# Mixture-of-experts stage: blocks of four 32-row groups in the second layer, first expert weights loaded during routing

**Profile.** The page is one execution under the profiler, slowest core; times in us unless marked ns, Lnnn a source line. Parts: engine busy times, 40 slices in busy tenths (PEclk is TensorE's granted clock), DMA queues, the critical chain, the costliest instruction groups (busy, mean ns, idle before and its releaser), DMA issues. The chain is left out here.

```text
span 2157.9 us, 25227 instructions
## 1 busy us (share of the span) xinstructions
PE 1884.8 (87%) x7456; PEld 893.9 (41%) x7456; DVE 828.5 (38%) x2631; ACT 446.3 (21%) x990; POOL 257.8 (12%) x349
## 2 busy tenths in 40 slices
PE   5999898889999999999939996676769999999996
PEld 1465554444444444444414444343433333333332
DVE  0353332454333333333236424453534434443433
ACT  2245442211111111111112113212111111111111
POOL 2002220011122212112100000122010000000000
PEclk8999999889999999999978899777889999999999
DMA  8033335055999999999967200435079999999992
GB/s 303 15 112 133 141 105 222 20 198 202 375 412 405 405 395 386 398 376 399 373 259 266 89 26 1 162 131 206 20 280 372 394 400 397 388 405 388 386 405 104
DMA packets 130348, 564.11 MB, mean 261 GB/s; under 512 B 24560, under 2 KB 26224, under 8 KB 78320
## 3 DMA queue, kind: packets, MB, share of 16 engines
q1 hardware_dynamic: 110752, 521.38, 60.8%
q0 software_dynamic: 19536, 41.98, 5.1%
HBM read 561.62 MB, written 30.51 MB: 274 GB/s over the span
## 5 line engine op out<-in xcount | busy, mean ns | idle before, releaser
L1706 PE MATMUL ps<-ring,x_T 128*128 128x512 f32 x576 | 258.2, 602 | 19.5 <-DMA ring<-in_exp_w_up 17.6
L1709 PE MATMUL ps<-ring_more,x_T 128*64 128x512 f32 x512 | 226.6, 595 | 0.0
L1709 PE MATMUL ps<-ring_last,x_T 128*64 128x512 f32 x512 | 226.6, 596 | 0.0
L1943 DVE TENSOR_TENSOR vT<-vT,ps 128x512 f32<-128x512 f32 x132 | 90.9, 688 | 282.2 <-PE ps L1789 282.2
L1789 PE MATMUL ps<-y,weights_of_slots 128*128 128x512 f32 x264 | 147.7, 643 | 22.4 <-DVE vT L1943 21.1
L1706 PEld LDWEIGHTS ps<-ring,x_T 128*128 128x128 f32 x576 | 107.6, 192 | 142.5 <-issue 142.4
L1972 ACT ACTIVATE silu<-ps 128x256 f32<-128x256 f32 x83 | 31.8, 383 | 623.5 <-PE ps L1709 371.3
L2021 ACT ACTIVATE y<-ps 128x512 f32<-128x512 f32 x166 | 90.1, 595 | 293.4 <-PE ps L1731 186.8
L1633 POOL TENSOR_TENSOR held<-const 128x1 f32<-128x1 f32 x136 | 26.1, 193 | 921.9 <-DVE from_row L1850 469.1
L1728 PE MATMUL ps<-ring,hidden_T 128*128 128x512 f32 x288 | 129.7, 593 | 0.0
L1709 PEld LDWEIGHTS ps<-ring_more,x_T 128*64 128x64 f32 x512 | 67.5, 137 | 129.5 <-issue 128.6
(11 more groups left out here) (377 smaller groups left out, 2597.5 us busy)
## 6 DMA issues: line engine op xcount, KB each, us to landing
ring<-in_exp_w_gate SPq DMA_DIRECT2D x64, 1024.0 KB, 11.1
ring<-in_exp_w_up SPq DMA_DIRECT2D x64, 1024.0 KB, 13.8
ring<-in_exp_w_down SPq DMA_DIRECT2D x64, 1024.0 KB, 16.9
ring<-in_ada_w SPq DMA_DIRECT2D x24, 2048.0 KB, 9.4
ring_more<-in_exp_w_gate SPq DMA_DIRECT2D x32, 1024.0 KB, 10.3
ring_more<-in_exp_w_up SPq DMA_DIRECT2D x32, 1024.0 KB, 13.0
ring_more<-in_exp_w_down SPq DMA_DIRECT2D x32, 1024.0 KB, 6.2
ring_last<-in_exp_w_gate SPq DMA_DIRECT2D x32, 1024.0 KB, 14.3
```

The costliest lines, as they stand in the source:

```text
L1706: mm = pe.matmul(ps[:, GUB, :], xT[:, of.j, c, :], gu[of.quarters[0]][:, c, :, :], start=(c == 0), stop=(c == KC - 1))
L1709: mm = pe.matmul(ps[halves[h], GUB, :], xT[:, of.j, c, halves[h]], gu[q][:, c, :, :], start=(c == 0), stop=(c == KC - 1))
L1943: dve.tensor_tensor(f[:, t, cols], f[:, t, cols], ps[:, bank, :], ALU.add).then_inc(s_cba, 1)
```

**Timings so far.**

| quantity | value |
|---|---|
| median of 3 runs | 2161.41 us (2159.78 to 2166.89) |
| the profiled execution | 2159.73 us, span 2157.9 us |
| PE busy | 1884.8 us, 87% of the span |
| DVE busy | 828.5 us, 38% |
| DMA | 564.11 MB, mean 261 GB/s |
| second layer, 1800 to 1900 us | PE 96.68 us busy, DMA share 0.97, 395 GB/s |

**Reference program.**

```python
N_EXPERTS = 64; TOP_K = 8; EXPERT_FF = 256; D_MODEL = 1024
def moe_ffn(t, router_w, router_b, w_gate, w_up, w_down, sh_gate, sh_up, sh_down):
    scores = jax.nn.sigmoid((t @ router_w).astype(jnp.float32))
    ...
    _, top_idx = lax.top_k(masked, TOP_K)
    ...
    shared = (jax.nn.silu(t @ sh_gate) * (t @ sh_up)) @ sh_down
    def body(acc, blk):
        e, tok, w = blk
        xb = t[tok]
        hid = jax.nn.silu(xb @ w_gate[e]) * (xb @ w_up[e])
        yb = (hid @ w_down[e]) * w[:, None].astype(t.dtype)
        return acc.at[tok].add(yb), None
```

**Change tried.** The second layer's block now has four groups of 32 rows, and a group belongs to one expert. A turn has three blocks and eight experts; expert p uses quarter p modulo 4, so each quarter is loaded twice in a turn. There are 25 blocks (4 first ones and 7 turns of 3) when no expert exceeds its room; ranks 0 to 3 have room for 96 rows, 4 to 31 for 64, 32 to 63 for 32. An expert over its room gets 64 rows in an extra block, and extra blocks come in whole turns. In both layers the first three experts' weights are issued by SyncE inside the routing, once the list of experts is there; clearing `x` and writing the constant parts of `spot` moved there too, to ScalarE. The second layer reuses memory that is free for some small tiles. The diff, cut to its core:

```diff
-PLANS = (Plan([(0, 0), (0, 0), (1, 1), (1, 1), (2, 3)], [(0, 0), (1, 1), (2, 3)], 2),
-         Plan([(0, 0), (1, 1), (2, 3)], [(0, 1), (2, 3)], 1))
+PLANS = (Plan([(0, 0), (0, 0), (1, 1), (1, 1), (2, 3)], [(0, 0), (1, 1), (2, 3)], (SEQ + CTX) * TOPK),
+         Plan([(0, 0, 0, 1), (2, 2, 2, 3), (4, 4, 4, 5), (6, 6, 6, 7)], [(0, 0, 1, 2), (3, 3, 4, 5), (6, 6, 7, 7)], SEQ * TOPK))
...
+                @block.sync
+                def _(sp):
+                    sp.wait_ge(s_list, 1)
+                    for q in range(UNROLL - 1):
+                        self.load_expert(sp, layer, plan.listed_groups + q, q)
...
-                    def load_behind(turn, before):
+                    def load_behind(turn, before, ends=False):
                         blocks = plan.first if before is None else plan.turn
-                        last = [max(i for i, b in enumerate(blocks) if q in b) for q in range(UNROLL)]
+                        last = [max(i for i, b in enumerate(blocks) if p in b) for p in range(E)]
+
+                        def follow(place):
+                            used = [p for p in range(E) if last[p] == place and not (ends and p + UNROLL >= E)]
+                            return [(p % UNROLL, expert(before, p + UNROLL) if p + UNROLL < E else expert(turn, p + UNROLL - E)) for p in used]
+
                         for place in range(len(blocks) + 1):
                             if place < len(blocks):
-                                free = [(q, expert(turn, q)) for q in range(UNROLL) if last[q] == place]
+                                free = follow(place)
                                 if free:
                                     sp.wait_ge(s_mm, At(before, place).b + 1)
                                 for q, e in free:
                                     gate_up(e, q)
-                            free = [(q, expert(turn, q)) for q in range(UNROLL) if last[q] == place - 1]
+                            free = follow(place - 1)
                             if free:
                                 sp.wait_ge(s_dm, At(before, place - 1).b + 1)
                             for q, e in free:
                                 down(e, q)
...
-                    for q in range(UNROLL):
-                        e = expert(None, q)
-                        if q == UNROLL - 1:
-                            sp.wait_ge(s_sd, n)
-                        gate_up(e, q)
-                        down(e, q)
-                        if q == 0:
-                            sp.wait_ge(s_x[0], 16)
+                    e = expert(None, UNROLL - 1)
+                    sp.wait_ge(s_sd, n)
+                    gate_up(e, UNROLL - 1)
+                    down(e, UNROLL - 1)
...
-                                for h, q in enumerate(of.quarters):
-                                    mm = pe.matmul(ps[halves[h], GUB, :], xT[:, of.j, c, halves[h]], gu[q][:, c, :, :], start=(c == 0), stop=(c == KC - 1))
+                                for g, p in enumerate(of.parts):
+                                    mm = pe.matmul(ps[groups[g], GUB, :], xT[:, of.j, c, groups[g]], gu[p % UNROLL][:, c, :, :], start=(c == 0), stop=(c == KC - 1))
```

More of the change, by code:

```diff
@@ L62, with __init__ @@
 class Plan:
[L68 to L72, removed]
+    def __init__(self, first, turn, rows):
+        self.first, self.turn = first, turn
+        self.groups = len(turn[0])
+        self.group_rows = P // self.groups
+        self.experts = max(max(b) for b in turn) + 1
+        self.cycles = self.experts // UNROLL
+        self.turns = NE // self.experts
+        self.more = -(-rows // 64 // len(turn)) + 1
@@ L73, in __init__ @@
         all_turns = [first] + [turn] * (self.turns - 1 + self.more + 1)
+        self.main = P * (len(first) + len(turn) * (self.turns - 1))
         self.place, self.room = np.zeros(NE), np.zeros(NE)
-        rank_h, over_h, rank_l, over_l = [], [], [], []
-        self.main = len(first) * 2 + len(turn) * 2 * (self.turns - 1)
+        rank_g, over_g, rank_l, over_l = [], [], [], []
+        size = [[sum(b.count(p) for b in blocks) for p in range(self.experts)] for blocks in (first, turn)]
+        big = [p for p in range(self.experts) if size[0][p] > max(size[1])]
@@ L77, in __init__ @@
+        small = [p for p in range(self.experts) if p not in big]
+        order = sorted(range(self.experts), key=lambda p: -size[1][p])
         for i, blocks in enumerate(all_turns):
-            halves = [q for b in blocks for q in b]
-            at = len(rank_h)
+            groups = [p for b in blocks for p in b]
+            at = len(rank_g)
             if i < self.turns:
-                ranks = [0, 1, NE - 2, NE - 1] if i == 0 else [2 + (self.turns - 1) * q + i - 1 for q in range(UNROLL)]
-                for q in range(UNROLL):
[L83 to L86, removed]
+                if i == 0:
+                    ranks = [big.index(p) if p in big else NE - len(small) + small.index(p) for p in range(self.experts)]
+                else:
+                    ranks = [len(big) + (self.turns - 1) * order.index(p) + i - 1 for p in range(self.experts)]
+                for p in range(self.experts):
+                    self.place[ranks[p]] = self.group_rows * (at + groups.index(p)) + 1
+                    self.room[ranks[p]] = self.group_rows * groups.count(p)
+                rank_g += [ranks[p] for p in groups]
+                over_g += [-1] * len(groups)
@@ L87, in __init__ @@
                 rank_l += ranks
-                over_l += [-1] * UNROLL
+                over_l += [-1] * self.experts
             else:
[L90 to L95, removed]
@@ L96, in __init__ @@
-        self.rank, self.over = np.array(rank_h + rank_l), np.array(over_h + over_l)
+                entry = [(i - self.turns) * len(turn) + b for b in range(len(turn))]
+                rank_g += [-1] * len(groups)
+                over_g += [entry[b] if g * self.group_rows < 64 else -1 for b in range(len(turn)) for g in range(self.groups)]
+                rank_l += [-1] * self.experts
+                over_l += [max([entry[b] for b in range(len(turn)) if turn[b][0] == p], default=-1) for p in range(self.experts)]
@@ L132, in const_table @@
             cols[f"{name}{dim}"] = v.reshape(NL, P, dim).transpose(1, 0, 2).reshape(P, NL * dim)
+    pairs = (np.stack([np.array([[1, P, -FAR, 0, 0], [TOPK, TOPK * P, -FAR, q < 64, q >= 64]]).reshape(-1) for q in range(P)]),
+             np.stack([np.array([[1, P, -FAR] + [0] * 12, [0] * 3 + [q // 32 == g for g in range(4) for _ in range(3)], [1, P, -FAR - P] + [0] * 12]).reshape(-1) for q in range(P)]))
     for layer, plan in enumerate(PLANS):
-        for name, v in (("tab", np.concatenate([plan.place, plan.room])), ("rank", plan.rank), ("over", plan.over)):
-            cols[f"{name}{layer}"] = np.broadcast_to(v[None, :], (P, len(v)))
-    cols["half_first"] = np.broadcast_to(64 * np.arange(max(plan.halves for plan in PLANS))[None, :] + 1, (P, max(plan.halves for plan in PLANS)))
+        for name, v in (("tab", np.concatenate([plan.place, plan.room])), ("rank", plan.rank), ("over", plan.over), ("first", plan.group_rows * np.arange(plan.listed_groups) + 1), ("pair", pairs[layer])):
+            cols[f"{name}{layer}"] = np.broadcast_to(v, (P, v.shape[-1]))
     cols["excess"] = np.broadcast_to(64 * np.arange(8)[None, :], (P, 8))
@@ L382, in route_tables @@
     def route_tables(self, st, layer):
-        mine = [CONST[f"{name}{layer}"] for name in ("tab", "rank", "over")]
-        all_ = [CONST[name] for name in ("half_first", "excess")]
+        mine = [CONST[f"{name}{layer}"] for name in ("tab", "rank", "over", "first", "pair")]
+        all_ = [CONST["excess"]]
         n_mine, n_all = sum(n for _, n in mine), sum(n for _, n in all_)
@@ L1243, in experts @@
                 plan = PLANS[layer]
-                self.block_expert = self.sb(s0, "block_expert", [1, plan.halves + plan.loads], I32)
+                self.block_expert = self.sb(s0, "block_expert", [1, plan.listed_groups + plan.loads], I32)
                 self.turns = self.sb(s0, "turns", [1, 1], I32)
@@ L1254, in experts @@
                 self.place = self.sb(s0, "place_of_expert", [P, NT, NE])
-                self.route(layer, n, router, vT)
+                self.plan_turns(s0, layer, n)
+                self.route(layer, n, router, vT, mixed)
                 held.close()
@@ L1266, in route @@
             rb = router[1]
[L1267 to L1270, removed]
+            spare = spare[:].rearrange("p t d -> p (t d)")
+            score, sel, masked, left, over, jump, steps = (spare[:, i * n * NE:(i + 1) * n * NE].rearrange("p (t e) -> p t e", t=n) for i in range(7))
             top8 = self.sb(st, "top8", [P, n, NG, 8])
@@ L1280, in route @@
             plan = PLANS[layer]
-            listed = plan.halves + plan.loads
+            listed = plan.listed_groups + plan.loads
             count = self.sb(st, "count", [NE, 1])
@@ L1290, in route @@
```

(111 more changed lines are left out.)

81 lines of the change are left out of this document (37 added, 44 removed).

**Forecast.** The prediction took TensorE and the weight loads as both nearly full in the second layer's blocks, with loads setting the new pace. It summed 2161 + 30 (turns) - 8 (head) - 12 (fewer blocks, last turn) = 2171 us, range 2135 to 2200.

**Effect.** Change in run time: +3.0%.

The changed kernel took 2228.55 us, the median of 4 runs (2221.49 to 2229.72), against 2160.69 us before (2159.78 to 2166.89): 1.0298 times as long, with a 95% interval of 1.0272 to 1.0325. That is 68 us slower. The profiled execution has a span of 2227.9 us. The DMA moved as much as before, 564.42 MB, and TensorE was busy for less time, 1809.9 us instead of 1884.8.

What follows compares the result with a forecast made beforehand.

Steps and rivals of the forecast that it cites:

- That a block of four groups costs TensorE no more than one of two: Second layer's expert blocks: sixteen 32-column matmuls, four groups beside each other, keep gate and up near 6.9 us.
- The length of a turn: Second layer: eight experts on four buffers take about 71 us instead of 66.2; seven turns lose about 30 us.
- The credit of 12 us for fewer blocks and a last turn without prefetch: Second layer: 25 blocks instead of 33 and a last turn that prefetches nothing give back about 12 us.
- The credit of 8 us for the head: Before each layer's first expert product: earlier weight loads give back 3 us in the second layer, 5 in the first.
- The rival, a turn of 62 us and 2125 us: Second layer's loads run without gaps, a turn takes 62 us, kernel ends near 2125 us; faster was given 0.33.

**Why the prediction missed.**

The sign was right, the size was not: 2171 us was forecast, within 2135 to 2200, and 2228.55 measured. The forecast let longer turns cost 30 us and gave back 12 for fewer blocks and 8 for an earlier start of the loads. The turns cost half as much again, and neither credit came.

**The main cause.** The second layer's turn of eight experts on four weight buffers takes 74.1 us, where two old turns for as many experts take 66.2. It takes that long because SyncE issues the gate and up loads of the turn's second block behind a wait for the down product of the block before and the two down halves that this product frees: TensorE stands 16.0 us a turn at those loads, once more 4.2 us at down halves that stand behind six other loads, and works at half its clock behind both. With only the old blocks put back the kernel took 2170.0 us, 58.5 less than the changed one. With the blocks kept and only those two down halves issued behind the gate and up loads it took 2154.0 us, less than the 2161.4 us of before: 74.5 us less than the changed kernel, a turn of 63.7 us and a gap of 5.8. Behind the second layer's first product the profiled runs differ by 72.3 us; the rest stood ahead of it, in code that the reordering leaves as it is.

**That a block of four groups costs TensorE no more than one of two: right.** Gate and up of four groups of 32 columns took 7.0 us at full clock, between 1838.91 and 1845.9, as those of two groups of 64 did before; the matmuls of the four groups start within 0.02 us. By the Trainium skill, "TensorE: Matmul & The Clock Gate", Part 3, small matmuls placed on different 32 x 32 tiles of the array run at the same time; the trace agrees. No expert exceeded its room either: 25 blocks ran.

**The length of a turn: right about the long gap, too short in its sum.** The prediction made a turn 71 us long, with one gap of 13 us and 2.5 us lost to the clock, and let seven turns lose 30 us. Between the end of the first block's gate and up and the start of the second's it counted 23.8 us (6.5, 15 and 2.3) and 25.6 were measured, 16.0 of them idle; 2.9 us of these are SyncE between its last down load and its next gate load. From the end of the second block's gate and up to the next turn's it counted 30 us, as the time of eleven loads, and 33.1 were measured (1880.73 to 1913.86). TensorE's own work is 26.1 of these; the rest is a second wait of 4.3 us and 2.7 us lost to the clock behind it, which the sum did not have: the down product there took 6.3 us instead of 3.6. At 74.1 us a turn loses 7.9 us, not 4 to 5 as forecast, and six turns lose 47.

**The credit of 12 us for fewer blocks and a last turn without prefetch: this step failed outright.** It was not worked out from anything, and seven of the eight blocks less were already in the comparison of a new turn of three with two old ones of four. From the second layer's first gate and up product to the end the kernel with the old blocks took 572.1 us (1597.70 to 2169.8) and the changed one 623.0 (1604.92 to 2227.9), 50.9 more. The six full turns explain 47 of them, and nothing came back: the first eight experts took 82.1 us in four blocks where they took 80.9 in five, and the last turn 94.2 us where the last two old ones took 93.8, for it has the long gap too, 14.7 us.

**The credit of 8 us for the head: wrong in its sign.** The head is what lies between the start of a layer's routing and its first expert product; the first weights are now loaded within it. The prediction counted 3 us back in the second layer and 5 in the first. With the old blocks and the new head the kernel took 1.0039 times as long as before (1.0022 to 1.0056), 8.6 us more. The second layer's head took 47.2 us in it instead of 43.2, and 49.2 to 49.7 in the four kernels with the new blocks; the first layer's took 54.1 to 56.8 us in the five instead of 53.8. With the old blocks the second layer's list of experts took 19.0 us from the start of the routing instead of 16.9, the first product followed it after 28.2 instead of 26.3 us, and the rows that this product waits for came 7.3 instead of 2.8 us after TensorE was ready. Weights were loaded earlier that nobody waited for, and the gathered rows, which were waited for, shared the DMA with them. By the Trainium skill, "DMA: Bandwidth & Descriptors", "Issuing engines are not separate DMA queues", transfers started by different engines end up on the same 16 DMA engines and interleave; the longer wait for the rows agrees. No run moved the early loads alone, so their share is read from the traces only, and the head is not the whole of the 8.6 us. The two profiled runs differ by 11.9 us: 3.9 were there before the first layer's routing, in code that the change does not touch, 2.1 came in the first head, 2.3 between the first head and the second layer's routing, 4.0 in the second head, and behind it the new kernel was 0.4 us faster. Over the five kernels with the new head the first routing began between 415.4 and 418.7 us, at 414.0 before, and the second between 1543.8 and 1555.5, at 1542.2 before; whether that is the build or chance was not tested.

**The rival, a turn of 62 us and 2125 us, did not happen,** but its turn was near: with the order of the issue mended a turn took 63.7 us at a DMA share of 0.99. That kernel took 2154.0 and not 2125 us. Its turns still had gaps of 5.8 and 4.3 us, and from its first expert product to its end it was 21.8 us faster than the kernel before (550.7 against 572.5), but that product came 14.2 us later, 6.5 of them by the second head.

**The changed kernel's time as a sum.** The forecast 2171, plus 33 (50.9 measured from the first product to the end, where 30 - 12 = 18 was forecast), plus 17 (head at +8.6 instead of -8), makes 2221 us. The changed kernel's first product in the second layer began 7.2 us later than that of the kernel with the old blocks. 5.0 of these were there before that layer's routing, in code that the two share, and their cause stays open; 2.2 came within the head. With them it makes 2228, near what was measured. One profiled run of each kernel stands in this sum, so an agreement to 1 us is luck.

**What to carry to other kernels.**

When loads are issued by one engine in program order, each wait in that order delays all loads behind it, also those whose buffers have long been free; put the load that the next product needs first, and the halves that are needed later behind it. With eight experts to a turn on four buffers one such wait cost 10 us a turn, so count, for each product, what must be issued after which event, before counting engine time. Loads moved earlier help only if something waits for them; here the small transfer that was waited for came later with them.

**What was not expected of the hardware.**

- Behind the wait of 4.18 us at the down product the matmuls are listed with 1.07 us instead of 0.6, and the whole product took 6.1 us instead of 3.6. Behind the wait of 16.0 us the granted clock read 0.50 and the first five steps of gate and up took 0.85 us each instead of 0.43, the whole product 9.2 instead of 7.0: by the clock the short wait cost as much as the long one. By the Trainium skill, "TensorE: Matmul & The Clock Gate", Part 1, the idle array runs at 1.2 GHz and the busy one at 2.4; the rows agree with both levels. Matmuls that nobody reads, in the gaps, kept the clock at 1.00, and a turn took 70.4 us instead of 74.1 although they are work added.
- Halving the bytes of every load shortened the wait for them only from 16.0 to 11.0 us. The DMA was busy 0.62 of the time for 209 GB/s with half loads of 512 KB, and 0.85 of it for 349 GB/s with loads of 1024 KB: half the bytes took more than half the time.
- SyncE took 2.9 us from one load to the next across the end of its loop, where it reads three expert numbers from memory, 0.27 us each; inside one expert two loads are 0.43 us apart.
